# Moving the scan's scores and key transposes by one half unit inside each head

## The chip, the cores and the metric

The kernel runs on one core of one Trainium2 chip. The metric is the device time of one execution in microseconds (us), taken as the median over runs. Five engines work side by side, each with its own queue of instructions and synchronised by semaphores: TensorE (PE, with its weight loads listed as PEld), VectorE (DVE), ScalarE (ACT), GpSimd (POOL) and SyncE (SP), which here issues the large DMAs.

## The reference, cut to what matters

One layer works on 512 latent tokens and 256 context tokens of width 2048: normalisation and modulation, one input projection, two groups of heads side by side, an output projection with a gated residual, a squared-ReLU MLP, and a last normalisation. The change concerns the second group, eight heads of a gated linear recurrence that runs in both directions:

```python
f = lbd + (1 - lbd) * jax.nn.sigmoid(z)      # decay per token and channel
k = 1 - f
...
b = jnp.cumsum(gi, axis=2)                   # gi = log(f)
o_inter = jnp.einsum('nhtk,nhkv->nhtv', qi * jnp.exp(b), state)
scores = jnp.einsum('nhtk,nhsk,nhtsk->nhts', qi, ki, jnp.exp(diff))
o_intra = jnp.einsum('nhts,nhsv->nhtv', scores, vi)
new_state = ...                              # exp(b_last) * state + (ki * exp(b_last - b)) by vi
```

So for each head a token's output is the sum over all tokens of (query times key times the product of the decays between the two tokens) times value, forward and backward, with a start state from the context. The output of a head is normalised and multiplied by silu of a gate.

## The kernel before, in words

**Weights.** All large weights come through one stream of units, 128 x 1024 numbers (512 KB) each. SP loads a unit into `raw` (4 buffers). ScalarE copies it to `w_hi` in a shorter format (L508, 2 buffers), GpSimd makes the rest `w_lo = raw - w_hi` (L480, here called the cut, 2 buffers), and PE multiplies three times (L1554 to L1556): w_hi by h_hi, w_hi by h_lo, w_lo by h_hi. The `w_hi` of unit n + 2 waits until PE has used unit n (`unit_used`); the cut follows that `w_hi`.

**A head on PE.** In the stretch of the heads, PE goes through 8 units a head: two each for query, forward gate, backward gate and output gate (`head_pe`, function `tall`). A unit has 8 k-tiles of 3 matmuls; the first four k-tiles are one half unit (12 matmuls), the last four the other. So a head has 16 half units, the slots 0 to 15; an even slot begins at the end of the unit before. While PE projects head h + 1, it also runs the scan of head h, in steps put between the half units: `tall` calls `between[0]` ahead of its first half and `between[1]` ahead of its second, and these run the steps that `STEP_SLOTS` lists for the slot. The last head's scan runs in the units of the next stage (U).

**The scan's steps on PE** (`step(h, i, takes)`):

- step 0: scores of every token with itself; it needs `ksum` (`scan_ready`).
- steps 1 to 7: scores of level i, where two halves of a block of 2^i tokens meet. Each is 4 matmuls of 128 x 128 x 128 in several passes (L1694) on `k_meet` and `q_meet`. Step i waits for `level_ready` (the copies for level i) and for the merge of level i - 2 (two banks take turns).
- step 8: six transposes of the decayed keys (L1700, L1701), which wait for `decayed` of level 7; ScalarE copies them to `ktok` (L621).
- step 9: keys by values (L1706, L1707), which waits for `ktok_ready`.
- step 10: the output of the head; step 11: the transposes of the normalised output (L1724).

**VectorE beside it** (`scan_dve`), in this order: `merge(h, 0)`, then for each level i from 1 to 7 `grow(h, i)` and `merge(h, i)`. `grow` makes the products of decays of the next level (`tot`, L1072), multiplies keys and queries in `kq` by them (L1077, L1079, two instructions), and then, below level 7, waits for step i and copies the operands of the next level:

```python
if i == LEVELS:
    dve.wait_ge(scores_done, 8 * h + i + 1)      # at level 7: ahead of tot
...
ins.then_inc(decayed, 1)                         # after the second multiply of kq
if i < LEVELS:
    dve.wait_ge(scores_done, 8 * h + i + 1)      # step i is done
    ...
    meet(2 * L)                                  # k_meet, q_meet (L1049), level_ready
```

`merge` (L1059) puts a level's scores into `score` under a mask, after step i. After level 7 come four sums for a modulation vector (`ada2_part`, L999), which have nothing to do with the scan, then the `states` (L1098), which wait for step 9, the gates of the next head (L1028 to L1037 and the first `meet`), the normalisation, and four more sums. In every second head `ada2_take` (L1006) stands after level 4.

**ScalarE beside it** (`head_act`): for unit j of a head the `w_hi` of unit j + 2, then, for some j, the projection's activation. For j = 4 it first copies `ktok` of the scanned head (waits for step 8), for j = 6 it squares the output (waits for step 10). In every second head PE runs the four small matmuls of `ada2_colsum` (L1652) after unit 1, ahead of slot 4.

The steps' places in the slots are written out by hand in `STEP_SLOTS`; nothing plans them.

Of the kernel before, what the change touches and what calls it, by code (L numbers as in the profile page):

```python
# [75 lines left out]
CHUNKS = 4  # L76


STEP_SLOTS = {0: [0, 1], 2: [2], 3: [3], 4: [4], 5: [5], 6: [6], 7: [7], 8: [8], 10: [9], 12: [10], 15: [11]}


def build(nc, ctx_x, x, w_stream, w_ada, cols, small, masks, bs_row, final_row, ws_t, out):
    with ExitStack() as stack:
# [1408 lines left out]
        def _(pe):  # L1492
# [234 lines left out]
            def steps(h, slot, takes=None):  # L1727
                if h is None or slot not in STEP_SLOTS:
                    return None

                def run():
                    for i in STEP_SLOTS[slot]:
                        step(h, i, takes)
                return run
# [253 lines left out]
```

## Time and profile before

| | |
|---|---|
| median of 3 runs | 2536.5 us (2536.28 to 2539.42) |
| span of the profiled execution, first to last instruction | 2532.3 us |
| PE busy | 2450.7 us, 97% |
| DVE busy | 1622.2 us, 64% |
| ACT busy | 840.2 us, 33% |
| POOL busy | 660.2 us, 26% |
| scans of the 8 heads, step 0 of the first to step 8 of the last | 365.9 to 802.2 us of the span |

The span is one execution, from its first to its last instruction; the run's time is measured around it and is some 4 us longer. A line of a timeline shows when an instruction began, how long it took, its engine, line and operation, and, in brackets, how long the engine stood idle before it and which instruction released it. Instructions of one kind that follow each other are merged into one line with a count.

### The profile page before, as it was taken

The page shows a single profiled execution, that of the slowest core. Times are in us where ns is not written, and L with a number is a line of the kernel's source. Part 1 is how long each engine was busy: PE and PEld are TensorE (multiplying, and loading weights), DVE is VectorE, ACT ScalarE, POOL GpSimd, SP SyncE. Part 2 cuts the span into 40 slices and gives each one's busy share as a digit, 9 for nine tenths or more (in the row PEclk, how much of TensorE's full clock was granted, in tenths as well). Part 3 has the DMA queues.
Part 4 walks back from the last instruction along what each step waited for, and adds up shares of the span by engine and source line. Part 5 has one row for each costly group of instructions (what it writes and reads, how often), then busy time and mean ns, then how long its engine had stood idle before and what let it go on. Part 6 is the DMA issues. An engine that isn't in the chain of part 4 may idle for free.

```text
span 2532.3 us, 32668 instructions
## 1 busy us (share of the span) xinstructions
PE 2450.7 (97%) x11840; PEld 2029.6 (80%) x11840; DVE 1622.2 (64%) x1824; ACT 840.2 (33%) x1020; POOL 660.2 (26%) x274
## 2 busy tenths in 40 slices
PE   6999999999999999997999999999999999999996
PEld 3689888888888887786788888888887888888885
DVE  4356557777767535667355555433339888889988
ACT  4244322223223223224233333333233333334443
POOL 0100243333333443342344444444430000000000
PEclk9999999999999999998999999999999999999998
DMA  9945643333333653553666666556667888998883
GB/s 365 366 126 164 193 156 111 108 108 100 108 117 116 216 175 92 182 191 127 225 235 223 233 221 224 175 182 236 231 225 282 312 300 289 367 343 290 317 302 128
DMA packets 185798, 535.59 MB, mean 212 GB/s; under 512 B 15088, under 2 KB 15344, under 8 KB 178544
## 3 DMA queue, kind: packets, MB, share of 16 engines
q1 hardware_dynamic: 185280, 533.88, 61.2%
q8 instruction: 56, 0.92, 0.1%
q10 hardware_dynamic: 432, 0.54, 0.1%
q14 instruction: 30, 0.25, 0.0%
HBM read 467.26 MB, written 67.12 MB: 211 GB/s over the span
## 4 chain that ended last, share of the span: by engine, by line
PE 54%; issue 28%; POOL 10%; DVE 3%; DMA 3%; ACT 1%; POOLq 0%; SPq 0%; DVEq 0%; ACTq 0%
POOL w_lo L480 10%; PE banks L1554 10%; PE banks L1556 10%; PE banks L1555 10%; PE banks L1909 6%; PE banks L1910 6%; PE banks L1911 6%; DMA raw<-in_w_stream 2%; PE banks L1516 1%; PE banks L1586 1%; PE banks L1587 1%; PE banks L1588 1%; DVE w_lo L1307 1%; DMA ada_w<-in_w_ada 1%; DVE y L1347 0%
## 5 line engine op out<-in xcount | busy, mean ns | idle before, releaser
L480 POOL TENSOR_TENSOR w_lo<-raw,w_hi 128x1024 fp32r<-128x1024 f32 x270 | 660.0, 2445 | 1227.9 <-ACT w_hi L508 1227.9
L508 ACT ACTIVATE w_hi<-raw 128x1024 fp32r<-128x1024 f32 x312 | 330.6, 1060 | 1218.9 <-PE banks L1556 943.4
L1554 PE MATMUL banks<-h_hi,w_hi 128*128 128x512 f32 x1696 | 671.0, 396 | 2.9 <-POOL w_lo L480 2.9
L1556 PE MATMUL banks<-h_hi,w_lo 128*128 128x512 f32 x1696 | 661.9, 390 | 0.0
L1555 PE MATMUL banks<-h_lo,w_hi 128*128 128x512 f32 x1696 | 661.5, 390 | 0.0
L1556 PEld LDWEIGHTS banks<-h_hi,w_lo 128*128 128x128 f32 x1696 | 318.9, 188 | 67.1
L1554 PEld LDWEIGHTS banks<-h_hi,w_hi 128*128 128x128 f32 x1696 | 319.3, 188 | 66.0 <-POOL w_lo L480 3.4
L1555 PEld LDWEIGHTS banks<-h_lo,w_hi 128*128 128x128 f32 x1696 | 319.5, 188 | 63.0
L791 ACT ACTIVATE w_hi<-raw 128x1024 fp32r<-128x1024 f32 x224 | 236.2, 1061 | 366.9 <-PE banks L1911 245.4
L1909 PE MATMUL banks<-w_hi,hid 128*128 128x512 f32 x896 | 350.3, 391 | 5.1 <-DVE y L1344 3.5
L1910 PE MATMUL banks<-w_lo,hid 128*128 128x512 f32 x896 | 349.6, 390 | 0.0
L1911 PE MATMUL banks<-w_hi,hid 128*128 128x512 f32 x896 | 349.5, 390 | 0.0
L1274 DVE TENSOR_TENSOR half<-relu_sb 128x512 f32<-128x512 f32 x64 | 129.8, 2030 | 296.9 <-DMA hid_kept<-half 195.8
L999 DVE SCALAR_TENSOR_TENSOR ada_acc<-ada_w,cs,ada_acc 128x512 f32<-128x512 f32 x240 | 254.1, 1059 | 87.8 <-DMA ada_w<-in_w_ada 80.0
L1307 DVE TENSOR_TENSOR w_lo<-raw,w_hi 128x1024 fp32r<-128x1024 f32 x224 | 270.9, 1217 | 25.7 <-ACT w_hi L791 25.7
L1909 PEld LDWEIGHTS banks<-w_hi,hid 128*128 128x128 f32 x896 | 168.5, 188 | 42.2 <-issue 3.9
L1911 PEld LDWEIGHTS banks<-w_hi,hid 128*128 128x128 f32 x896 | 168.7, 188 | 35.2
L1910 PEld LDWEIGHTS banks<-w_lo,hid 128*128 128x128 f32 x896 | 168.6, 188 | 34.7
L1568 PE MATMUL banks<-w_hi,h_hi 128*128 128x512 f32 x384 | 151.8, 395 | 9.0 <-DVE h_lo L1196 4.2
L1569 PE MATMUL banks<-w_lo,h_hi 128*128 128x512 f32 x384 | 151.1, 393 | 0.0
L1570 PE MATMUL banks<-w_hi,h_lo 128*128 128x512 f32 x384 | 150.9, 393 | 0.0
L1290 DVE TENSOR_TENSOR half<-half 128x1792 fp32r<-128x1792 f32 x32 | 86.9, 2715 | 83.7 <-ACT half L770 83.7
(218 smaller groups left out, 2581.9 us busy)
## 6 DMA issues: line engine op xcount, KB each, us to landing
raw<-in_w_stream SPq DMA_DIRECT2D x440, 512.0 KB, 4.0
hid<-hid_kept SPq DMA_DIRECT2D x112, 1024.0 KB, 7.2
ada_w<-in_w_ada SPq DMA_DIRECT2D x192, 512.0 KB, 5.1
hid_kept<-half SPq DMA_DIRECT2D x32, 1792.0 KB, 7.0
x_tok<-in_x SPq DMA_DIRECT2D x4, 1024.0 KB, 9.2
x_res<-in_x SPq DMA_DIRECT2D x4, 1024.0 KB, 8.0
x_kept<-x_res SPq DMA_DIRECT2D x4, 1024.0 KB, 9.4
x_mid<-x_kept SPq DMA_DIRECT2D x4, 1024.0 KB, 10.8
```

The source lines that it names most:

```text
L480: pool.tensor_tensor(w_lo[:, r % 2], raw[:, r], w_hi[:, r % 2].bitcast(F32), ALU.subtract).then_inc(lo_done, 1)
L508: act.activation(w_hi[:, r % 2], raw[:, r], ACT.Copy).then_inc(hi_done, 1)
L791: act.activation(operand_w(par, i)[0], raw_of(o), ACT.Copy).then_inc(hi_done, 1)
L999: dve.scalar_tensor_tensor(acc[:], w[:, m % 2, t], c, acc[:], ALU.mult, ALU.add).then_inc(ada_summed, 1)
L1307: dve.tensor_tensor(lo, raw_of(OPERAND[i // 2] + i % 2), hi.bitcast(F32), ALU.subtract).then_inc(lo2_done, 1)
L1554: pe.matmul(dst, wh, hi[:, kt], start=(kt == 0), stop=False)
L1555: pe.matmul(dst, wh, lo[:, kt], start=False, stop=False)
L1556: mm = pe.matmul(dst, wl, hi[:, kt], start=False, stop=(kt == KT - 1))
L1568: pe.matmul(b[:], xh, wh, start=(first and k == 0), stop=False)
L1909: pe.matmul(dst, xh, wh[:, ws_], start=start, stop=False, skip_group_check=True)
L1910: pe.matmul(dst, xh, wl[:, ws_], start=False, stop=False, skip_group_check=True)
L1911: mm = pe.matmul(dst, xl, wh[:, ws_], start=False, stop=(h == 1 and k == 1), skip_group_check=True)
```

## The change

Steps 2 to 7 (the scores of levels 2 to 7) and step 8 (the transposes of the keys) each go one slot later: from slots 2 to 8 to slots 3 to 9. Steps 0 and 1 stay in slot 0, steps 9, 10 and 11 in slots 10, 12 and 15. Slot 2 has no step any more, and steps 8 and 9 are one half unit apart instead of two. The other engines' programs are the same.

```diff
-STEP_SLOTS = {0: [0, 1], 2: [2], 3: [3], 4: [4], 5: [5], 6: [6], 7: [7], 8: [8], 10: [9], 12: [10], 15: [11]}
+STEP_SLOTS = {0: [0, 1], 3: [2], 4: [3], 5: [4], 6: [5], 7: [6], 8: [7], 9: [8], 10: [9], 12: [10], 15: [11]}
```

## Rows read from the trace of the kernel before

**Rows 1.** The page: busy time, share of the span, instructions.
```profile
PE 2450.7 (97%) x11840; PEld 2029.6 (80%) x11840; DVE 1622.2 (64%) x1824; ACT 840.2 (33%) x1020; POOL 660.2 (26%) x274
```
**Rows 2.** Busy time in the stretch of the scans, with PE's granted clock.
```profile
365.90:802.20 436.30, 428.61 (x2308) 365.03 (x2307) 336.37 (x515) 124.81 (x190) 148.46 (x60) 1.00 0.35 110
```
**Rows 3.** Waits, 360 to 820 us, PE and PEld: total us, times, longest.
```profile
PEld banks L1694 <- DVE q_meet L1049: 9.6, 10, 1.1
PEld banks L1694 <- issue: 4.1, 5, 1.2
...
PE banks L1694 <- DVE q_meet L1049: 7.7, 14, 0.8
```
**Rows 4.** Timeline of PE, head 0, ahead of step 4.
```profile
381.34 0.95 PE L1652 MATMUL banks<-ones,ada_acc 128*128 128x1 f32 x8
```
**Rows 5.** Timeline of head 1, around step 0: start, duration.
```profile
423.77 1.05 PE L1694 MATMUL banks<-q_sb,ksum 128*128 128x128 f32 x8
...
425.10 2.39 POOL L480 TENSOR_TENSOR w_lo<-raw,w_hi 128x1024 fp32r<-128x1024 f32 x1 [3.46 <-ACT w_hi L508]
425.47 2.57 DVE L1072 TENSOR_TENSOR tot<-tot 128x512 f32<-128x512 f32 x1
```
**Rows 6.** Timeline of head 1, steps 2 and 3.
```profile
431.01 1.05 PE L1694 MATMUL banks<-q_meet,k_meet 128*128 128x128 f32 x8
...
432.43 2.67 POOL L480 TENSOR_TENSOR w_lo<-raw,w_hi 128x1024 fp32r<-128x1024 f32 x1 [4.93 <-ACT w_hi L508]
...
432.77 2.61 DVE L1049 COPY q_meet<-kq 128x512 f32<-128x512 f32 x1
...
435.43 1.16 PE L1694 MATMUL banks<-q_meet,k_meet 128*128 128x128 f32 x8 [0.64 <-DVE q_meet L1049]
```
**Rows 7.** Timeline of head 1, steps 6 to 8.
```profile
447.14 1.05 PE L1694 MATMUL banks<-q_meet,k_meet 128*128 128x128 f32 x8
...
448.57 2.68 POOL L480 TENSOR_TENSOR w_lo<-raw,w_hi 128x1024 fp32r<-128x1024 f32 x1 [5.52 <-ACT w_hi L508]
448.57 0.42 DVE L1049 COPY q_meet<-kq 128x512 f32<-128x512 f32 x1
...
451.94 1.29 DVE L1079 TENSOR_TENSOR kq<-kq,tot 128x512 f32<-128x512 f32 x2
...
453.77 5.13 DVE L999 SCALAR_TENSOR_TENSOR ada_acc<-ada_w,cs,ada_acc 128x512 f32<-128x512 f32 x4
...
454.40 0.27 PE L1700 MATMUL banks<-ident,kq 128*128 128x128 f32 x1
```
**Rows 8.** Timeline of PE: step 0 and step 8, heads 0 and 7 (first and last of eight).
```profile
365.91 1.05 PE L1694 MATMUL banks<-q_sb,ksum 128*128 128x128 f32 x8
...
396.78 0.27 PE L1700 MATMUL banks<-ident,kq 128*128 128x128 f32 x1
...
770.84 1.05 PE L1694 MATMUL banks<-q_sb,ksum 128*128 128x128 f32 x8
...
802.18 0.27 PE L1700 MATMUL banks<-ident,kq 128*128 128x128 f32 x1
```
**Rows 9.** Timeline ahead of head 0's scan: ksum, cut, k_meet.
```profile
361.53 0.69 DVE L1037 TENSOR_TENSOR ksum<-kq 128x512 f32<-128x512 f32 x1
361.81 2.66 POOL L480 TENSOR_TENSOR w_lo<-raw,w_hi 128x1024 fp32r<-128x1024 f32 x1 [3.05 <-ACT w_hi L508]
362.14 2.70 DVE L1049 COPY k_meet<-kq 128x512 f32<-128x512 f32 x1
```
**Rows 10.** Timeline of head 3: q_meet, step 7.
```profile
563.98 2.62 DVE L1049 COPY q_meet<-kq 128x512 f32<-128x512 f32 x1
...
566.65 1.16 PE L1694 MATMUL banks<-q_meet,k_meet 128*128 128x128 f32 x8 [0.32 <-DVE q_meet L1049]
```
**Rows 11.** Line L1079, 360 to 825 us: duration ns min/median/max.
```profile
L1079 DVE TENSOR_TENSOR kq<-kq,tot x96: 673/683/692, 373.1 to 800.5; 128x512 f32<-128x512 f32 x96
```
**Rows 12.** Timeline of VectorE, head 4: the totals behind step 7.
```profile
625.90 0.17 DVE L1072 TENSOR_TENSOR tot<-tot 128x8 f32<-128x8 f32 x1 [2.40 <-PE banks L1694]
```

## The prediction

> **What bounds the kernel now.** I read the page first: TensorE (PE) is busy for 97% of the span [rows 1], and in the stretch of the scans its granted clock is 1.00 [rows 2]. A gain or a loss here can only be time in which PE stands still. Then I read the waits of that stretch: the only thing that PE waits for is a q_meet copy of VectorE, ahead of the scores (L1694), never longer than 1.1 us; the 4.1 us called issue lie where the colsum matmuls (L1652) run ahead of slot 4 in four heads [rows 3, 4]. A colsum costs about 0.82 us (from 381.34 to step 4 at 382.15).
>
> How much PE loses I take from the time between step 0 and the first key transpose (step 8). In head 1, steps 6, 7 and 8, which nothing holds up, follow each other by 3.63 us (447.14 to 454.40 is twice that) [rows 7]; steps 0 and 2, with step 1 and two half units between them, lie 7.24 apart (423.77, 431.01) [rows 5, 6]. Unhindered it would take 7.24 + 6 x 3.63 = 29.02 us. The eight heads took from 30.87 (head 0) to 31.34 (head 7), together 247.35 [rows 8]. Less 8 x 29.02 that is 15.2 us, less 4 x 0.82 of colsum 11.9 us. That is all that the present order loses and all that a better one can win: 0.47%.
>
> **Why PE waits.** In slot 2, step 2 starts at 431.01, at a unit's end. That end also lets ScalarE make the next w_hi, and GpSimd starts the cut w_lo 1.42 us after it. VectorE has just begun k_meet (432.42); q_meet behind it, normally 0.42 us, takes 2.61 and ends 0.28 us after the cut; step 3 starts 0.05 us later, 4.42 instead of 3.63 us after step 2 [rows 6]. The cut and the copies exclude each other, and a cut that already waits goes ahead of VectorE's next instruction: the cut asked for at 361.81, while ksum ran, took 2.66 instead of 2.39 us (so it began 0.55 us into ksum), and k_meet behind it took 2.70 [rows 9]. So it matters what VectorE does 1.33 to 1.43 us after a unit's end.
>
> **What the change moves.** No instruction is added or removed, and no DMA is moved. PE's instructions of steps 2 to 8 go behind 12 more weight matmuls (2.73 us). Steps 9, 10 and 11 stay in slots 10, 12 and 15, so the unhindered length of a head is the same. What is new is the parity: steps 3, 5 and 7 now stand at unit ends (slots 4, 6, 8), steps 2, 4, 6 and 8 in mid-unit.
>
> *Step 2* (slot 3) would start one half unit later, 7.24 + 2.73 = 9.97 us after step 0; its copies are there 6.4 us after it (430.14 in head 1). The cut of slot 2 finds VectorE idle. The old stop ahead of step 3 goes in all heads: 0.79 us, and 0.12 behind each stop, since the next spacing is 3.75.
>
> *Steps 3 and 5* (slots 4 and 6): their k_meet can begin 1.09 us after the unit's end, so q_meet wants to start at 1.43, against a cut at 1.33 to 1.43. Before, this happened after step 6 (slot 6) in all eight heads: six times q_meet got through (at 448.57 it took 0.42, and the cut waited and took 2.68 [rows 7]), twice it lost (563.98: 2.62; step 7 at 566.65 came 4.10 us after step 6 [rows 10]). A loss costs 4.10 - 3.63 + 0.12 = 0.6 us. In the four heads with a colsum ahead of slot 4, the cut already runs when step 3 ends; the old price of that, behind 382.15, is a spacing of 3.71: 0.08. In the same heads ada2_take puts 0.06 us ahead of step 5's copies, so I count a loss there. For the other four I count 2 in 8 after each of the two steps, 0.3 a head. Sum: 4 x 0.7 + 4 x 0.3 = 4.0 us. Bounds: nothing, and 16 losses, 9.6 us.
>
> *Step 7* (slot 8) is the main point. grow(7) waits for step 7, then runs one small product of totals and two 0.64 us multiplies of kq; step 8's transposes wait for them (`decayed`). Before, step 7 lay in mid-unit: the multiplies ran at 451.94, just after the cut that ended at 451.25, step 8 came on time, and the next cut hit only the ada2 sums (5.13 us for four of about 0.75), for which nobody waited [rows 7]. Now let b be the unit's end at which step 7 starts. Totals at b + 1.09, multiplies from b + 1.17, cut asked for at b + 1.33 to b + 1.43, inside the first multiply. As in [rows 9] it begins 0.55 us into that multiply, at b + 1.72, and ends at b + 4.11. The second multiply then ends 0.55 us after the cut, as the large product of totals does (425.47 + 2.57 = 428.04; the cut ended at 427.49) [rows 5]: b + 4.66. Step 8 starts at b + 4.71 instead of b + 3.63: 1.08, with the 0.12 behind it 1.2 us. In heads 4 to 7 the totals come 0.19 us later (in head 4 at 625.90 after step 7 at 624.62 [rows 12]), about level with the cut; if it goes ahead of both multiplies the wait is 1.5. I take 1.4. Sum: 4 x 1.2 + 4 x 1.4 = 10.4 us. Lower bound: 0, if the multiplies are free of the cut; the 96 of them took 673 to 692 ns [rows 11], but no cut began inside one before. Upper bound: 8 x 1.5 = 12. I take the middle since ksum and the product of totals are the same operation, tensor_tensor on two operands in SBUF, and both met the cut.
>
> The Trainium skill ("SBUF — State Buffer", section "Who interferes with whom") says that a VectorE instruction with two SBUF inputs contends with a GpSimd instruction that reads SBUF, and that the later one fully blocks. By that rule the multiplies block and the sum is 2539; by the 96 unstretched multiplies alone it would be 2528.6. No row of this case shows such a multiply under a cut.
>
> **What hides the rest.** Step 8 to step 9 shrinks from two half units to one: the transposes end at about b + 5.5, the two ktok copies take 0.87 us on ScalarE, whose sigmoid is done by then (before, 3.2 us after slot 8's start), so ktok is there at b + 6.5; step 9 can start only at b + 8.2. Cover 1.7 us; the w_hi queued behind ktok on ScalarE needs that same unit's end. On VectorE, merge(7) and four ada2 sums end at b + 7.9; before, it waited 3.3 us for step 9's products, now still about 2. SP's next ada2 load (465.39 in head 1) needs sums that now end some 6 us ahead of it.
>
> **Sum.** 11.9 goes, 10.4 + 4.0 = 14.4 comes: +2.5. The profiled span is 2532.3, the median of the runs 2536.5, so 4.2 lie around the span: 2532.3 + 2.5 + 4.2 = 2539.0.
>
> **Rivals.** A measurement of this kernel tells 0.2% (5.1 us) from no change.
> 1. *The stop moves to step 8, the total is about level* (above): 2539, own range 2534 to 2541.5, chance 0.61. That the change does next to nothing is in this case: 2536.5.
> 2. *VectorE holds the cut off through both multiplies, or they do not contend*: step 8 is on time, only the 4.0 remain: 11.9 - 4.0 = 7.9 us faster, 2528.6. For it: a q_meet directly behind a k_meet held the cut off six times of eight. Against: there the cut came within 0.01 us of q_meet, here it comes some 0.4 us ahead of the second multiply. It decides where step 8 waits less than 0.35 us a head (8 x 0.35 = 7.9 - 5.1). Chance 0.24.
> 3. *The cuts come at 1.33*: every q_meet behind steps 3 and 5 loses. 16 x 0.6 + 10.4 = 20.0, less 11.9: 8.1 slower, 2544.6. It decides once 11 of the 16 are lost (5.1 + 11.9 - 10.4 = 6.6). For it: the two losses in eight came with cuts at 1.33 and 1.34; against: the other six came at 1.42. Chance 0.15.
>
> **The numbers.** Faster by over 0.2% 0.24, within 0.61, slower 0.15. The range 2528 to 2543 holds case 1, two thirds of case 2 (whose own scatter is some 2 us) and a third of case 3.
>
> **What would show it.** Right: PE waits for grow(7)'s multiply (L1079) ahead of L1700 in eight heads, about 1 us each; one of grow(7)'s two multiplies takes 2.7 to 3 us; no stop ahead of step 3; the ada2 sums behind merge(7) take about 0.75 us each; the time from step 0 to step 9 stays level within 0.5 us a head. Wrong: step 8 follows step 7 by 3.63 us (case 2), or PE stops ahead of steps 4 and 6 in all heads (case 3), or ScalarE's w_hi or step 9 waits for ktok.

## The result, and the profile after

The changed kernel took 2542.9 us (median of 12 runs, 2540.4 to 2544.2), the kernel before in the same rounds 2537.8 (12 runs, 2536.3 to 2539.8). The ratio is 1.0019, with a 95% interval of 1.0011 to 1.0028: the change makes the kernel 5 us slower. That lies inside the range that was given, but only 0.1 us below its upper end (2543), and 3.9 us above the forecast of 2539. Of the 3.9 us, 1.3 are the start: the forecast began from 2536.5 for the kernel before, which took 2537.8 in these rounds.

The waits of the stretch of the scans, first PE, then PEld, then VectorE (total us, times, longest), answer to [rows 3]:

```profile
PE banks L1700 <- DVE kq L1079: 9.0, 8, 1.2
PE banks L1694 <- DVE q_meet L1049: 3.6, 10, 0.4
...
PEld banks L1700 <- issue: 12.2, 8, 1.6
PEld banks L1694 <- DVE q_meet L1049: 6.1, 8, 0.8
...
DVE state L1098 <- PE banks L1707: 13.2, 8, 1.9
```

The first row is new: PE stops ahead of step 8 (L1700), in all eight heads, for the multiplies of `grow(7)` (L1079). The q_meet row has 10 stops on PE where it had 14. VectorE's wait for step 9's products has halved from 25.8 us. The row PEld ... issue is the same stop seen from the weight loads, whose release the profile can't name; it is not another 12 us.

The timeline of head 1 shows both kinds of stop. First slot 4, with step 3 at a unit's end (start, duration, engine, line; in brackets the idle time before and its releaser):

```profile
438.56 1.05 PE L1694 MATMUL banks<-q_meet,k_meet 128*128 128x128 f32 x8
439.65 0.43 DVE L1049 COPY k_meet<-kq 128x512 f32<-128x512 f32 x1 [0.85 <-PE banks L1694]
...
439.89 2.44 POOL L480 TENSOR_TENSOR w_lo<-raw,w_hi 128x1024 fp32r<-128x1024 f32 x1 [3.89 <-ACT w_hi L508]
439.99 2.62 DVE L1049 COPY q_meet<-kq 128x512 f32<-128x512 f32 x1
...
442.67 1.16 PE L1694 MATMUL banks<-q_meet,k_meet 128*128 128x128 f32 x8 [0.32 <-DVE q_meet L1049]
```

VectorE was waiting for step 3, so it was not late. But the cut came 1.33 us after the step's start, 0.10 us ahead of q_meet, and q_meet took 2.62 us. Then slots 8 and 9 of the same head, the counterpart of [rows 7]:

```profile
453.67 1.05 PE L1694 MATMUL banks<-q_meet,k_meet 128*128 128x128 f32 x8
454.76 0.17 DVE L1072 TENSOR_TENSOR tot<-tot 128x8 f32<-128x8 f32 x1 [1.47 <-PE banks L1694]
454.85 3.48 DVE L1079 TENSOR_TENSOR kq<-kq,tot 128x512 f32<-128x512 f32 x2
...
455.00 2.77 POOL L480 TENSOR_TENSOR w_lo<-raw,w_hi 128x1024 fp32r<-128x1024 f32 x1 [4.49 <-ACT w_hi L508]
...
458.48 0.30 PE L1700 MATMUL banks<-ident,kq 128*128 128x128 f32 x1 [1.02 <-DVE kq L1079]
...
458.87 3.10 DVE L999 SCALAR_TENSOR_TENSOR ada_acc<-ada_w,cs,ada_acc 128x512 f32<-128x512 f32 x4
```

The two multiplies take 3.48 us instead of 1.29; the ada2 sums behind them, which had met the cut before and took 5.13 us, now take 3.10. In head 4, where the totals come later, the cut goes ahead of both multiplies:

```profile
629.61 1.05 PE L1694 MATMUL banks<-q_meet,k_meet 128*128 128x128 f32 x8
...
630.89 0.17 DVE L1072 TENSOR_TENSOR tot<-tot 128x8 f32<-128x8 f32 x1 [1.65 <-PE banks L1694]
630.94 2.39 POOL L480 TENSOR_TENSOR w_lo<-raw,w_hi 128x1024 fp32r<-128x1024 f32 x1 [5.41 <-ACT w_hi L508]
630.97 3.50 DVE L1079 TENSOR_TENSOR kq<-kq,tot 128x512 f32<-128x512 f32 x2
...
634.62 0.30 PE L1700 MATMUL banks<-ident,kq 128*128 128x128 f32 x1 [1.23 <-DVE kq L1079]
```

Over the eight heads, line L1079 (duration in ns, min/median/max) no longer ends at 692:

```profile
L1079 DVE TENSOR_TENSOR kq<-kq,tot x96: 674/684/2908, 373.4 to 809.6; 128x512 f32<-128x512 f32 x96
```

**Where the 5 us are.** For every kernel I took from the timelines of its one profiled execution the time from step 0 to the first matmul of step 9 and summed it over the eight heads: 296.4 us before, 301.7 after, so 5.3 more. The timed medians differ by 5.1. The change is therefore accounted for inside the scans. A head got longer by 0.94, 0.20, 0.94, 0.23, 1.13, 1.02, 0.39 and 0.44 us.

### The profile page after: what moved, and what is told of

Its sections match the earlier page's. It is cut to its first block, busy times and chain, and to the rows that moved or that the text cites. A ratio compares the mean times of both kernels' runs of the same rounds, so it can differ in the third digit from the quotient of the medians.

```text
span 2539.8 us, 32668 instructions
## 1 busy us (share of the span) xinstructions
PE 2448.1 (96%) x11840; PEld 2024.9 (80%) x11840; DVE 1625.4 (64%) x1824; ACT 839.1 (33%) x1020; POOL 656.5 (26%) x274
## 4 chain that ended last, share of the span: by engine, by line
PE 48%; issue 30%; POOL 10%; DVE 7%; DMA 4%; ACT 1%; SPq 0%; POOLq 0%; DVEq 0%; ACTq 0%
POOL w_lo L480 10%; PE banks L1554 10%; PE banks L1556 10%; PE banks L1555 10%; PE banks L1909 4%; PE banks L1910 4%; PE banks L1911 4%; DMA raw<-in_w_stream 3%; DVE w_lo L1307 2%; DVE y L1347 1%; PE banks L1516 1%; PE banks L1586 1%; PE banks L1587 1%; DVE raw L1314 1%; PE banks L1588 1%
## 5 line engine op out<-in xcount | busy, mean ns | idle before, releaser
L1274 DVE TENSOR_TENSOR half<-relu_sb 128x512 f32<-128x512 f32 x64 | 136.4, 2133 | 289.0 <-DMA hid_kept<-half 197.2
L999 DVE SCALAR_TENSOR_TENSOR ada_acc<-ada_w,cs,ada_acc 128x512 f32<-128x512 f32 x240 | 237.7, 990 | 88.2 <-DMA ada_w<-in_w_ada 80.9
```

Source lines behind the costliest of these rows:

```text
L999: dve.scalar_tensor_tensor(acc[:], w[:, m % 2, t], c, acc[:], ALU.mult, ALU.add).then_inc(ada_summed, 1)
```

## The experiments

In all of them the theory is that the cut on GpSimd and VectorE's copies and multiplies exclude each other, and that the change moves the loss from the copies to `grow(7)`. The main rival is lateness: steps that stand later make VectorE or the steps behind them late. Ratios are to the kernel before, each timed in the same rounds on the same chip (its median was 2537.8 us beside the changed kernel, 2536.4 beside e1, e2, e3 and e6, 2536.5 beside the other four). From the timelines come two sums: A, over eight heads, from step 0 to step 9, and B, over seven heads, from step 0 to the next head's step 0. How well A repeats can be seen from two pairs: before and e4, after and e7 differ by 0.1 us and less.

| run | ratio, 95% interval | median us | A, us | B, us |
|---|---|---|---|---|
| before | 1 | see above | 296.4 | 404.9 |
| after | 1.0019 (1.0011 to 1.0028) | 2542.9 | 301.7 | 409.8 |
| e1_cut_behind_grow7 | 0.9975 (0.9964 to 0.9986) | 2529.3 | 290.4 | 400.0 |
| e2_cuts_behind_meets | 0.9995 (0.9986 to 1.0004) | 2536.0 | 295.2 | 404.6 |
| e3_all_three_cuts | 0.9949 (0.9936 to 0.9963) | 2524.6 | 284.6 | 395.5 |
| e7_loops_split_only | 1.0026 (1.0015 to 1.0036) | 2542.1 | 301.7 | 409.8 |
| e4_only_step8 | 1.0000 (0.9991 to 1.0009) | 2536.0 | 296.3 | 404.9 |
| e8_only_7_and_8 | 1.0042 (1.0028 to 1.0056) | 2546.0 | 305.6 | 413.4 |
| e6_parity_back | 0.9972 (0.9960 to 0.9984) | 2530.5 | step 9 in another slot | 400.7 |
| e5_before_cuts_held | 0.9967 (0.9955 to 0.9980) | 2528.0 | 285.4 | 396.0 |

**Holding the cuts back.** Three runs change only GpSimd in the changed kernel: its loop is split, and in the units during which a head is scanned, a cut waits for VectorE.

```diff
...
+            held = {3: (level_ready, -3), 4: (level_ready, -1), 5: (decayed, 0)}
+            with pool.Fori(1, HEADS + 1) as hh:
+                for r in range(8):
+                    if r in held:
+                        s, o = held[r]
+                        pool.wait_ge(s, 7 * hh + o)
+                    lo_unit(2 * hh + (U_HEADS // 4 + r // 4), r % 4)
...
```

That is e3; e1 has only the entry 5 (the cut that begins in slot 8), e2 only 3 and 4 (those of slots 4 and 6).

> The changed kernel, but in the units of a scan GpSimd's cut that begins in slot 8 (for unit 5) waits until grow(7) has made its two multiplies. Port theory (the cut goes between step 7's two multiplies and holds up step 8): the stop ahead of step 8, 1.18 to 1.40 us a head in the trace, goes in all eight heads, with its restart 10.8 us; 2542.9 - 10.8 = 2532.1, ratio to the kernel before 0.9978. The stops ahead of steps 4 and 6 stay. Rival (grow(7) is simply late because its steps are late, or the transposes are held up by something else): the stop ahead of step 8 stays, ratio 1.002. Second rival (the held-back cut is missed by the matmuls of slot 10): a wait of PE for the cut appears, ratio above 1.002.

Measured: 0.9975 against 0.9978 expected; against the changed kernel A falls by 11.2 us. Step 8 follows step 7 by 3.63 us in all heads. The timeline of head 1 in this kernel:

```profile
453.18 1.05 PE L1704 MATMUL banks<-q_meet,k_meet 128*128 128x128 f32 x8
454.26 0.17 DVE L1082 TENSOR_TENSOR tot<-tot 128x8 f32<-128x8 f32 x1 [1.47 <-PE banks L1704]
454.35 1.29 DVE L1089 TENSOR_TENSOR kq<-kq,tot 128x512 f32<-128x512 f32 x2
...
455.80 2.39 POOL L480 TENSOR_TENSOR w_lo<-raw,w_hi 128x1024 fp32r<-128x1024 f32 x1 [5.78 <-DVE kq L1089]
456.18 4.92 DVE L1009 SCALAR_TENSOR_TENSOR ada_acc<-ada_w,cs,ada_acc 128x512 f32<-128x512 f32 x4
456.81 0.27 PE L1710 MATMUL banks<-ident,kq 128*128 128x128 f32 x1
```

The multiplies are back at 1.29 us, step 8 has no stop, and the cut hits the ada2 sums again (4.92 us), as it did before the change. PE never waits for the held cut. The rival of lateness falls for this stop: every step stands where it stood in the changed kernel.

Not all of the 11.2 us belongs to step 8. PE's stops for q_meet are nine here, where the changed kernel had ten:

```profile
PE banks L1704 <- DVE q_meet L1059: 3.2, 9, 0.4
```

The one that is gone is that of head 5 ahead of step 6, 0.6 us, in a slot whose cut is not held. So step 8's share is 10.6 us, and e3 against e2, where no q_meet is stopped, gives the same (295.2 - 284.6).

> The changed kernel, but the cuts that begin in slots 4 and 6 (for units 3 and 4) wait until the copies for steps 4 and 6 are made. Port theory (q_meet loses a race with the cut by less than 0.1 us): the ten stops ahead of steps 4 and 6, about 0.6 us each, go, 6 us; 2537, ratio 0.9996. The stop ahead of step 8 stays at 1.2 to 1.4 us. Rival (VectorE's chain is too long for one half unit a level, so that steps 4 and 6 or 5 and 7 are late anyway): the stops stay or move by one step, ratio 1.002.

Measured: 0.9995 against 0.9996; A falls by 6.5 us. The stops ahead of steps 4 and 6 are gone, those ahead of step 8 are as they were. PE's waits in this kernel:

```profile
PE banks L1710 <- DVE kq L1089: 9.0, 8, 1.2
```

> Both together: the cuts of slots 4, 6 and 8 wait for the copies for steps 4 and 6 and for grow(7). Port theory: no stop of PE in the scans is left; 5.1 - 10.8 - 6 = 11.7 us faster than the kernel before, 2526, ratio 0.9954, the sum of the two runs before it. Rival (held-back cuts push VectorE's chain or the next w_hi late): less than the sum, and new waits of PE.

Measured: 0.9949 against 0.9954. The view of waits lists nothing for PE or PEld in the scans. A falls by 17.1 us against the changed kernel, 0.6 less than the 11.2 + 6.5 of the two parts, which both count the stop of head 5. GpSimd's waits show where the time went, off the path:

```profile
POOL w_lo L480 <- ACT w_hi L518: 186.2, 44, 5.8
POOL w_lo L480 <- DVE q_meet L1059: 81.9, 16, 5.5
POOL w_lo L480 <- DVE kq L1089: 42.0, 8, 5.4
```

In every second head step 0 to step 9 now takes 35.13 us; the prediction's spacings give 35.14 for a head that nothing holds up (29.02 + 6.12).

> The changed kernel with GpSimd's loop split as in the runs with held cuts, but no cut held: what the split loop alone is worth. Port theory: nothing, ratio to the kernel before 1.002 as the change itself. Rival (part of the gain of the held cuts comes from GpSimd's shorter loops): clearly below 1.002.

Measured: 1.0026 (1.0015 to 1.0036); A is 301.7 us, as with the change alone, and PE's waits are the same (9.0 us for L1079's line in 8 stops, 3.6 for q_meet in 10). The split loop gives nothing; the gain of the three runs is that of the held cuts.

**Moving other parts of the order.**

Only the entries of `STEP_SLOTS` that differ or stand beside them are shown:

```text
 e4: 7: [7], 9: [8], 10: [9]                    (steps 2 to 7 as before)
 e8: 6: [6], 8: [7], 9: [8], 10: [9]            (steps 2 to 6 as before)
 e6: 3: [2], 5: [3], 6: [4], 7: [5], 8: [6], 9: [7], 10: [8], 11: [9]          (steps 10 and 11 as before)
```

> The kernel before with step 8 alone one slot later (slot 9); steps 2 to 7 as before. Port theory: nothing held step 8 up before and nothing does now, step 9 stays in slot 10 and ktok has some 1.7 us of cover: no change, ratio 1.000 (within 0.0010). Rival (the closeness of steps 8 and 9 costs: step 9 or the next w_hi waits for ktok): slower, up to the 5 us of the whole change, ratio 1.002, with a wait ahead of step 9.

Measured: 1.0000, A 296.3 against 296.4. PE's waits are those of the kernel before to the digit (7.7 us in 14 stops). The half unit between steps 8 and 9 is enough; ktok is not the cause.

> The kernel before with steps 7 and 8 alone one slot later (slots 8 and 9); steps 2 to 6 as before. Port theory: the old stops ahead of steps 3 and 5 stay (those ahead of step 7, two heads, some 1.2 us, go), and the full stop ahead of step 8 comes, 10.8 us: +9.6 us, ratio 1.0038, slower than the whole change. Rival (the stop ahead of step 8 comes from the whole chain being later): no stop or a smaller one, ratio 1.000 to 1.002.

Measured: 1.0042 against 1.0038, A 9.3 us longer than before. PE's waits have the full new stop and nearly all of the old ones:

```profile
PE banks L1700 <- DVE kq L1079: 9.0, 8, 1.2
PE banks L1694 <- DVE q_meet L1049: 7.0, 12, 0.8
```

VectorE had waited 4.93 us for step 7 in head 1 of this run and was not late at all. Since step 8 alone in its new slot costs nothing (e4), step 7's place at a unit's end alone brings the stop.

> Step 2 stays in slot 3, but steps 3 to 8 go to slots 5 to 10 and step 9 to slot 11: later still, with the parity of the kernel before (step 7 in mid-unit). Theory (it is the place within the unit that matters, not lateness): no stop ahead of step 8; what is left are the lost races behind steps 4 and 6, at 10 of 16 as in the changed kernel 6 us; 11.9 - 6 = 6 us faster than before, ratio 0.9977. Rival (lateness itself costs: everything behind step 8 has less cover): slower than the changed kernel, ratio above 1.002, with waits ahead of steps 9 or 10.

Measured: 0.9972 against 0.9977. Steps 3 to 8 stand later than in the changed kernel, and the kernel is faster than before. B is 400.7 us against 404.9 before and 409.8 after. PE's waits show no stop ahead of step 8; lost races remain:

```profile
PE banks L1694 <- DVE q_meet L1049: 3.5, 10, 0.4
```

These are ten as in the changed kernel, but not the same ten: behind step 4 in slot 6 two of eight are lost (heads 3 and 7), behind step 6 in slot 8 all eight. That the count came out as expected is luck. Lateness as the cause is out: what costs is which step stands at a unit's end.

> The kernel before (steps in their old slots), but the cuts that begin in slots 2, 4 and 6 wait until the copies for steps 3, 5 and 7 are made. Port theory: the loss of the old order, 11.9 us, goes without any step moved: ratio 0.9953, about level with the changed kernel with all three cuts held (0.9949). Rival (the old order is too tight for VectorE, one half unit a level, whatever the cuts do): stops remain ahead of steps 4 or 6, ratio 0.997 to 1.000.

Measured: 0.9967, short of the 0.9953 expected, whose gain lies just outside the interval's faster end (0.9955). A falls by 11.0 us against the kernel before, which would be 0.9957 and lies inside the interval. What is left in the trace are short waits of the weight loads, three of them for q_meet, in the old order's tighter steps:

```profile
PEld banks L1704 <- DVE q_meet L1059: 0.9, 3, 0.3
```

So by A nearly all that the old order lost (11.0 of 11.8 us) can be had without moving a step; the timed gain is 8.5 us. The two held versions, e5 and e3, differ by 0.8 us in A; the intervals of the timed ratios overlap and don't tell them apart.

## Why the prediction was right, and what was off

*The bound.* PE's stops were indeed all that the change could touch: 5.3 us in the heads, 5.1 in the medians. The most that could be won was put at 11.9 us; e3 takes 11.8 from A against the kernel before.

*Step 2 and the old stop ahead of step 3.* As forecast: no stop ahead of step 3 in any head, VectorE waits for step 2 (2.5 us in head 1).

*Step 8: 10.4 forecast, 10.6 measured* (e3 against e2; e1 against the changed kernel, less the race of head 5). The mechanism was right in its details: in head 1 the cut ended at 455.00 + 2.77 = 457.77, b + 4.10 with b = 453.67 (forecast b + 4.11), and the second multiply at 454.85 + 3.48 = 458.33, b + 4.66 (forecast the same). Step 8 followed at b + 4.81, not b + 4.71: its transposes start 0.15 us after the multiply, where a score step had started 0.05 after its copy. In heads 4 to 7 the cut did go ahead of both multiplies; there step 8 comes 5.02 us after step 7. That is 4 x 1.18 + 4 x 1.39 = 10.3 us of waiting, and the rest is the restart behind it, 0.04 a head where 0.12 was forecast. Of the two prices in the text, the blocked multiplies and the 96 unstretched ones, the first held. The rule of the Trainium skill ("SBUF — State Buffer", "Who interferes with whom") agrees with 3.48 us for two multiplies of 0.68.

*The races behind steps 3 and 5: 4.0 forecast, 6.5 measured* (e2 against the changed kernel). This is the term that was mis-sized. The price of a loss was right, 4.11 - 3.63 + 0.12 = 0.6 (438.56, 442.67); the count was not, six losses forecast and ten measured. In the even heads step 4 was safe, as forecast, and three of the four races behind step 5 were lost where four had been counted. Wrong was "2 in 8" for the other four heads: q_meet lost all four races in slot 4 and three of four in slot 6. The rate was that of step 6 in slot 6, taken over all eight heads, but the two losses there lay in heads 3 and 7, both among these four. And for slot 4 the kernel before had shown the cut's time: in the same four heads it came 1.33 or 1.34 us after step 4. Head 1 of the kernel before, slot 4:

```profile
439.18 1.05 PE L1694 MATMUL banks<-q_meet,k_meet 128*128 128x128 f32 x8
...
440.37 0.43 DVE L1049 COPY k_meet<-kq 128x512 f32<-128x512 f32 x1
440.52 2.53 POOL L480 TENSOR_TENSOR w_lo<-raw,w_hi 128x1024 fp32r<-128x1024 f32 x1 [5.42 <-ACT w_hi L508]
440.71 2.62 DVE L1049 COPY q_meet<-kq 128x512 f32<-128x512 f32 x1
```

Read from the same slot in the same heads, the count would have been four in slot 4, two in slot 6 and the four of the even heads: ten.

*The sum.* +2.5 forecast, +5.3 in the heads. The races came out 2.5 higher, step 8 0.2 higher, and the old loss was 11.8 instead of 11.9: 10.6 + 6.5 - 11.8 = 5.3. So the rise is twice the forecast one. The measured +5.1 stands where the prediction drew the line between cases 1 and 3, and the median above case 1's own range (to 2541.5); of the eleven lost races that were to decide for case 3, ten came. "Level within 0.5 us a head" held in four heads of eight. That the median is still 0.1 us inside the whole range is luck: a race costs 0.6 us, and that of head 5 went one way here and the other way in e1, with every step in the same slot.

Two readings of the prediction were off without touching the sum. Its 30.87 to 31.34 us are the first and the last head, not the least and the most: heads 1 and 5 took 30.6. And the 4.2 us around the span ("some 4 us" where the span is explained) are 2.0 us around the span (2541.8 to 2539.8 for the profiled execution of the changed kernel); the rest would then be that the profiled execution of the kernel before was a quick one. The sum starts from the median and ends there, so this drops out.

*What hides the rest.* The covers held: step 9 never waits, e4 changes nothing, VectorE still waits 1.7 us a head for step 9's products (forecast about 2).

## What to carry to other kernels

When two engines exclude each other as here, a step's place within the cycle of the other engine can count for more than its distance from its producer: moving work by one half unit gave VectorE the slack that it lacked and put its last multiplies under the cut. Look for the work that the blocking engine falls on, and move the blocker, not the blocked: holding three cuts until VectorE's copies or multiplies were done, on an engine that has time to spare, won 0.3% with the steps in their old slots and 0.5% with the steps moved, where moving the steps alone lost 0.2%. And when a race is decided by less than 0.1 us, take its odds only from the same place in the schedule, here the same slot and head, or count the loss in full as a bound.

## What the runs showed of the hardware that was not expected

Where no colsum comes in between, the cut begins about 1.33 or about 1.42 us after the scores that stand at the unit's end (439.89 after 438.56; in the kernel before 432.43 after 431.01), and no cut that is not held lies between the two. Which of them it is goes by the slot and the head, not by the step: in slot 6 it is 1.33 or 1.34 in heads 3 and 7 and 1.42 in the other six, behind step 6 (before), step 5 (after) and step 4 (e6) alike; in slot 8 it is 1.33 in all eight (after, e6, e7, e8). The difference is already there when ScalarE begins the w_hi, 0.20 or 0.28 us after the step (438.76 after 438.56; 431.29 after 431.01). Why ScalarE begins at the one or the other stays open.

How close the race is shows in head 5, slot 6. In the changed kernel:

```profile
681.78 2.40 POOL L480 TENSOR_TENSOR w_lo<-raw,w_hi 128x1024 fp32r<-128x1024 f32 x1 [5.49 <-ACT w_hi L508]
681.81 2.65 DVE L1049 COPY q_meet<-kq 128x512 f32<-128x512 f32 x1
```

And in e1:

```profile
676.23 2.68 POOL L480 TENSOR_TENSOR w_lo<-raw,w_hi 128x1024 fp32r<-128x1024 f32 x1 [5.51 <-ACT w_hi L518]
676.24 0.42 DVE L1059 COPY q_meet<-kq 128x512 f32<-128x512 f32 x1
```

A q_meet that begins 0.01 us behind the cut's start still goes first and takes 0.42 us; at 0.03 us it takes 2.65. In the scans of before, after, e1, e4, e6, e7 and e8 every q_meet that began within 0.02 us behind a cut won, and every one that began more than 0.02 and up to 0.35 us behind it lost.

A waiting cut gets in between two VectorE instructions of one kind that follow each other without a gap (the two multiplies in heads 0 to 3). The moment at which it really begins is not recorded; reckoned back from its end by the 2.39 us of a free cut, it lies 0.14 us before the first one's recorded end: 0.55 us into an instruction of 0.69 [rows 9], 0.53 us into the first multiply of head 1 in the changed kernel (the cut ended 2.92 us after that multiply's start), and 0.29 us into the k_meet of 0.43 in slot 4 of that head (442.33 - 2.39 = 439.94, k_meet from 439.65).
